# Lag kernels written to memory as eight shifted copies, and residual rows read contiguously

## The edit

`kb_dram` becomes 128 rows (8 time steps by 16 channels) of 32 groups by 128 columns, the layout of `toep`. GpSimd writes each evacuated `kbp` eight times, each copy shifted by one lag, ahead of its fourth link of the chain; ScalarE's four writes go. `toep` is then read in two DMAs over all 128 partitions instead of 16 over 16 partitions each. The host appends the core's own residual rows to `x`, so that `xres` is one read that is contiguous in each partition.

```diff
+XROW = KT * (NTOK + TOK)
...
-    kb_dram = nc.dram_tensor("kb_dram", [NPAIR * 32, LAGS * HD], F32).ap()
+    kb_dram = nc.dram_tensor("kb_dram", [CH, HD, G * P], F32).ap()
...
-        for c0, n, o in ((C_OWN, OWN, 0), (C_OCTX, OCTX, OWN)):
-            sp.dma_start(view(xres, o, [[TOK, KT], [1, n]]), dview(A["x"], c0, [[KT * NTOK, P], [NEAR, KT], [1, n]])).then_inc(sem("xres_in"), 16)
+        sp.dma_start(view(xres, 0, [[1, KT * TOK]]), dview(A["x"], KT * NTOK, [[XROW, P], [1, KT * TOK]])).then_inc(sem("xres_in"), 16)
...
+        def lag_windows(n):
+            pool.wait_ge(sem("kb_evac"), n + 1)
+            for w in range(CH):
+                nc.gpsimd.dma_start(dview(kb_dram, (CH - 1 - w) * HD * G * P + 8 * n * P, [[P, 8], [G * P, HD], [1, P]]),
+                                    kbp[n][:, w * HD:w * HD + P]).then_inc(sem("kb_out"), 16)
+
         pool.wait_ge(sem("chain_ready"), 1)
         for i in range(LINK):
+            if i == LINK - 1:
+                for n in range(4):
+                    lag_windows(n)
...
-        pool.wait_ge(sem("kb_out"), 64)
+        pool.wait_ge(sem("kb_out"), 64 * CH)
         pool.wait_ge(sem("taps"), 2)
-        rk = LAGS * HD
-        for s in range(CH):
-            for par in range(2):
-                nc.gpsimd.dma_start(view(toep, par * P, [[2 * P, NPAIR], [1, P]], 16 * s, 16),
-                                    dview(kb_dram, par * 16 * rk + (CH - 1 - s) * HD, [[rk, 16], [32 * rk, NPAIR], [1, P]])).then_inc(sem("toep_in"), 16)
+        for h in range(2):
+            nc.gpsimd.dma_start(view(toep, h * G // 2 * P, [[1, G // 2 * P]]),
+                                dview(kb_dram, h * G // 2 * P, [[G * P, P], [1, G // 2 * P]])).then_inc(sem("toep_in"), 16)
-        pool.wait_ge(sem("xres_in"), 32)
+        pool.wait_ge(sem("xres_in"), 16)
...
-        pe.wait_ge(sem("toep_in"), 256)
+        pe.wait_ge(sem("toep_in"), 32)
...
         def lags_out(n):
             act.wait_ge(sem("kb_done"), n + 1)
             A_(kbp[n][:, :], B[4 + n % 2][:, 0:LAGS * HD], ACT.Copy).then_inc(sem("kb_evac"), 1)
-            act.wait_ge(sem("kb_evac"), n + 1)
-            nc.scalar.dma_start(dview(kb_dram, n * P * LAGS * HD, [[LAGS * HD, P], [1, LAGS * HD]]), kbp[n][:, :]).then_inc(sem("kb_out"), 16)
...
+    sets.append(np.concatenate([latents[core * OWN:(core + 1) * OWN], context[core * OCTX:(core + 1) * OCTX]]))
```

More of the change, by code:

```diff
@@ L332, in far_in @@
             n = KT * P
-            sp.dma_start(view(xf[i % 2], 0, [[1, n]]), dview(A["x"], KT * NEAR + i * n, [[KT * NTOK, P], [1, n]])).then_inc(sem(f"xf{i % 2}_in"), 16)
+            sp.dma_start(view(xf[i % 2], 0, [[1, n]]), dview(A["x"], KT * NEAR + i * n, [[XROW, P], [1, n]])).then_inc(sem(f"xf{i % 2}_in"), 16)
         def rows_in(g):
@@ L346, in _ @@
         sp.dma_start(kc[:, 0:K_LATE], dview(A["consts"], 0, [[NK, P], [1, K_LATE]])).then_inc(sem("consts_in"), 16)
-        sp.dma_start(view(xW, 0, [[1, KT * NEAR]]), dview(A["x"], 0, [[KT * NTOK, P], [1, KT * NEAR]])).then_inc(sem("xW_in"), 16)
+        sp.dma_start(view(xW, 0, [[1, KT * NEAR]]), dview(A["x"], 0, [[XROW, P], [1, KT * NEAR]])).then_inc(sem("xW_in"), 16)
         chunks(*range(AT_WIN + 1))
@@ L1867, in build_program @@
     nc = bass.Bass("TRN2", target_bir_lowering=False)
-    shapes = {"x": [P, KT * NTOK], "weights": [NCHUNK, P, CHUNK], "params": [P, NV], "bc": [P, 4, Q, HD], "consts": [P, NK], "rows": [3, P, 8 * P]}
+    shapes = {"x": [P, XROW], "weights": [NCHUNK, P, CHUNK], "params": [P, NV], "bc": [P, 4, Q, HD], "consts": [P, NK], "rows": [3, P, 8 * P]}
     ins = {name: nc.dram_tensor(f"in_{name}", s, F32, kind="ExternalInput").ap() for name, s in shapes.items()}
```

## The computation

```python
h = _rmsnorm(x, norm1_g) * (1 + sc1) + sh1
z = h @ w_in                                   # ssm | pool | conv
for direction in (forward, backward):          # 32 groups, 64 complex states each
    bu = einsum('blgh,gph->blgp', ug, b_bar)
    h  = _diag_scan(bu, lam_bar, h0, reverse)
    y += einsum('blgp,ghp->blgh', h, c).real
y = gelu(y); y = y * sigmoid(y @ w_glu + b_glu)
x = x + g1 * (concat([y, y_pool, y_conv]) @ w_out)
h2 = _rmsnorm(x, norm2_g) * (1 + sc2) + sh2
x = x + g2 * ((silu(h2 @ ffn_w1) * (h2 @ ffn_w3)) @ ffn_w2)
```

## Baseline

| | |
|---|---|
| median of 3 runs | 400.08 us (399.77 to 400.62) |
| the profiled execution | 400.12 us; span of its slowest core (core 5) 398.6 us, of the others 392.3 to 395.9 us |
| TensorE busy | 349.6 us (88% of the span) |
| VectorE busy | 220.8 us (55%) |
| ScalarE busy | 119.0 us (30%) |
| GpSimd busy | 61.4 us (15%) |
| chain that ended last | TensorE 74%, VectorE 10%, DMA 7%, issue 4% |
| `toep` reads | 16 of 128 KB, median 9.6 us from issue to landing |
| `kb_dram` writes | 4 of 120 KB, median 2.2 us to landing |
| `xres` reads | 512 KB and 64 KB, 19.9 and 19.3 us to landing |

### Its profile

The page is one execution under the profiler, slowest core; times in us unless marked ns, Lnnn a source line. Parts: engine busy times, 40 slices in busy tenths (PEclk is TensorE's granted clock), DMA queues, the critical chain, the costliest instruction groups (busy, mean ns, idle before and its releaser), DMA issues.

```text
span 398.6 us, 8825 instructions; the slowest of 8 cores (392.3 to 398.6 us)
## 1 busy us (share of the span) xinstructions
PE 349.6 (88%) x3332; PEld 271.7 (68%) x3332; DVE 220.8 (55%) x475; ACT 119.0 (30%) x285; POOL 61.4 (15%) x98
## 2 busy tenths in 40 slices
PE   0384899999997999999976777999999999999994
PEld 0220798865555444465434667899999999999993
DVE  2889999999979898995788641324000000000015
ACT  3330735565723344552050323222000000000024
POOL 2200058342010022031800200630000000000000
PEclk9995799999999999999998898999999999999999
DMA  7999997348827645746999992866778676774001
GB/s 181 320 333 319 342 321 245 89 103 214 246 80 221 205 141 178 265 113 204 111 112 261 283 336 86 288 247 248 275 255 292 247 289 247 298 243 180 2 0 59
DMA packets 17080, 84.47 MB, mean 212 GB/s; under 512 B 3216, under 2 KB 5520, under 8 KB 8336
## 3 DMA queue, kind: packets, MB, share of 16 engines
q1 hardware_dynamic: 14608, 80.28, 61.5%
q0 software_dynamic: 1280, 2.62, 5.7%
q10 hardware_dynamic: 1152, 1.02, 0.8%
HBM read 82.28 MB, written 1.64 MB: 211 GB/s over the span
## 4 chain that ended last, share of the span: by engine, by line
PE 74%; DVE 10%; DMA 7%; issue 4%; ACT 3%; POOL 1%; DVEq 1%; SPq 0%; ACTq 0%; POOLq 0%
PE banks L947 18%; PE banks L958 10%; PE banks L628 9%; DMA ring<-in_weights 4%; PE banks L932 4%; PE banks L586 4%; PE banks L864 4%; PE banks L598 4%; PE banks L511 3%; PE banks L649 3%; DMA xW<-in_x 3%; PE banks L530 2%; PE banks L563 1%; PE banks L887 1%; PE banks L744 1%
## 5 line engine op out<-in xcount | busy, mean ns | idle before, releaser
L947 PE MATMUL banks<-h,ring 128*128 128x144 f32 x576 | 72.0, 286 | 0.0
L947 PEld LDWEIGHTS banks<-h,ring 128*128 128x128 f32 x576 | 71.2, 190 | 0.0
L1703 DVE TENSOR_TENSOR fT<-gs,banks 128x144 f32<-128x144 f32 x18 | 5.5, 304 | 99.2 <-ACT gs L1274 99.2
L628 PE MATMUL banks<-ring,xf 128*128 128x512 f32 x112 | 49.6, 596 | 0.0
L958 PE MATMUL banks<-fT,ring 128*128 128x144 f32 x320 | 40.8, 286 | 0.0
L958 PEld LDWEIGHTS banks<-fT,ring 128*128 128x128 f32 x320 | 39.9, 190 | 0.0
L628 PEld LDWEIGHTS banks<-ring,xf 128*128 128x128 f32 x112 | 20.7, 190 | 23.4 <-issue 23.4
L1274 ACT ACTIVATE gs<-banks 128x144 f32<-128x144 f32 x18 | 5.2, 291 | 99.7 <-PE banks L947 99.7
L511 PE MATMUL banks<-ring,condT 128*2 128x512 f32 x192 | 25.5, 630 | 8.0 <-DMA ring<-in_weights 7.9
L530 PE MATMUL banks<-sq,ones_d 128*128 128x336 f32 x16 | 7.8, 652 | 16.0 <-ACT sq L1130 16.0
L586 PE MATMUL banks<-xW,ring 128*128 128x208 f32 x96 | 19.0, 349 | 0.2 <-ACT xW L1138 0.2
(11 more groups left out here) (258 smaller groups left out, 562.2 us busy)
## 6 DMA issues: line engine op xcount, KB each, us to landing
ring<-in_weights SPq DMA_DIRECT2D x67, 1024.0 KB, 7.3
xf<-in_x SPq DMA_DIRECT2D x7, 512.0 KB, 4.2
toep<-kb_dram POOLq DMA_DIRECT2D x16, 128.0 KB, 9.6
brow<-in_rows SPq DMA_DIRECT2D x3, 512.0 KB, 22.3
xW<-in_x SPq DMA_DIRECT2D x1, 1344.0 KB, 10.2
out_tokens<-res SPq DMA_DIRECT2D x2, 288.0 KB, 2.2
braw<-in_bc SPq DMA_DIRECT2D x1, 512.0 KB, 17.3
cc<-in_bc SPq DMA_DIRECT2D x1, 512.0 KB, 23.9
```

The lines of the kernel that those rows point to most:

```text
L628: last = mm(B[i % 2][:, :], xf[i % 2][:, k, :], w_rows(k), start=(k == 0), stop=(k == KT - 1))
L947: last = mm(B[f % 4][:, TOK * e:TOK * e + TOK], w_tile(i, KT * e + k), h2[:, k, :], start=(k == 0), stop=(k == KT - 1))
```

## Measured

The kernel now needs 1.3% less time.

| | before | after |
|---|---|---|
| median | 400.11 us (399.77 to 400.62, 4 runs) | 394.72 us (394.29 to 396.67, 4 runs) |
| ratio after to before | | 0.9871, 95% interval 0.985 to 0.9891 |
| profiled execution | 400.12 us | 394.58 us |
| spans of the cores | 392.3 to 398.6 us, mean 394.7 | 391.2 to 393.0 us, mean 392.1 |
| TensorE / VectorE / GpSimd busy on the slowest core | 349.6 / 220.8 / 61.4 us | 351.3 / 220.0 / 70.9 us |

The engines do no less work. The slowest core (core 5 before, core 1 after) loses 5.6 us of span, the mean core 2.6 us: before, the slowest core lay 3.9 us above the mean, after it is 0.9 us.

A forecast was written before the change was run, and what follows sets the result against it. The prediction took VectorE and then TensorE, not the Toeplitz read, to pace the kernel around the change. Only half of one TensorE hole counted: 400.1 - 1.4 = 398.7 us, range 396.0 to 400.9.

The forecast's parts named there:

- I count half of it, 1.4 us: TensorE's 2.70 us hole at 231.67 us, taken as waiting for instructions: quieter memory was to save half, 1.4 us.
- the six chunks would be in earlier: SyncE's queue: contiguous residual rows let six weight chunks, 6 MB, start at about 205 and 212 us, landing before 240 us.
- An earlier matrix by itself lets TensorE idle in another place: worth about 0: TensorE before the gather: the 2.71 us wait for the Toeplitz read goes, but VectorE's products still hold it; about 0.
- The added writes: GpSimd: 32 small writes at 0.56 us each, chain step ending near 193 us, 13 us of slack; not on the path.
- The way to slower that the forecast named: GpSimd's writes at 1 us or more, matrix landing after 217 us: about 2.5 us lost, 402.6 us; slower 0.19.

## Looking back

### Why the kernel became faster by four times what was forecast

- **The main cause: TensorE waits less for its own code, because the weight chunks' traffic ends earlier.** Before, its stream of products had two holes in which it waited for no semaphore, behind 25 of the products with the scan states and behind 14 of the GLU's products, 3.0 us together on the mean core and 5.4 us on the slowest. They fall where 6 MB of weight chunks keep the transfer engines up to 99% busy. With the chunks started at 203.1 instead of 212.8 us (means of the cores) the last of them has landed at 231.2 instead of 238.8 us, and the holes are 0.5 us together. Holding only these chunks back, with the rest of the change in place, brought the holes back on all eight cores (4.4 us) and the time to 400.53 us, with a ratio of 1.0048 to the kernel before; no engine waited for the chunks themselves. That it is code that is missing is read from the traces: the holes stand at the same instruction on every core that has them, and in all 52 holes of the six profiled kernels TensorE goes on 0.8 to 1.6 us after a 16 KB packet of the profile's instruction queue has landed.

- **What delays the code is not settled.** The first such packet after TensorE's first state product, the one with which the first hole ends, takes 0.9 to 1.8 us itself over all six kernels, but it starts late: 5.2 us after that product on the mean core before, 3.2 us after the change and 5.7 us with the chunks held back. The Trainium skill, page "DMA: Bandwidth & Descriptors", section "Queues, rings and completion order", says that an engine serves its queues in turn and drains a whole packet, typically 9 to 17 descriptors, before it turns to the next. An estimate by that page: a weight row of 8 KB takes 0.41 us here (38 of them 98% of 16 engine-microseconds), so if each row is one descriptor, code could wait 3.7 to 7.0 us behind one packet; the holes, up to 3.8 us, would fit, but no run here shows that turn-taking itself.

- **"I count half of it, 1.4 us" was the step that failed.** The forecast found this mechanism, as a supposition, and that the six chunks would be in earlier was right. It then took half of the first hole (2.70 us) as the worth of the whole change, a half that no row gave. On the core that was slowest the whole of that hole went. The sum also left out the second hole (2.74 us on the same core), the slower products behind it (18 GLU products in 3.49 us; 18/32 of the 4.08 us that all 32 take without a hole are 2.3 us), and that the time is the slowest core's. That core won 7.6 us in the states, the GLU and the output projection behind it. The mean core won 3.6 us in the states and the GLU, 2.5 us of it holes and 1.1 us products that ran faster, for which no separate cause is shown; it began this stretch 1.0 us later, and behind it nothing changed, so its span fell by 2.6 us. The spans drew together from 392.3 to 398.6 us to 391.2 to 393.0 us.

- **"An earlier matrix by itself lets TensorE idle in another place: worth about 0" was right for the wait and wrong for the change.** On the core that was slowest, TensorE's wait for VectorE's products grew from 1.08 to 5.83 us as the wait for the matrix vanished. With only the residual rows read contiguously, and the matrix read as before, TensorE kept waits for the matrix of up to 3.68 us and the kernel took 395.35 us. But with only the matrix written and read in the new way, and the residual rows still read in many short rows, it took 394.84 us (a ratio of 0.9898 to the kernel before). The forecast gave the early chunks to the contiguous residual rows only. In fact the scattered residual read held SyncE's queue, in which the chunks stand behind it, for 14.1 to 16.7 us only beside the scattered reads of the matrix; without them it held it 5.8 to 9.5 us, and the chunks left at 204.6 us. Either half frees the queue, so their gains do not add.

- **The added writes were as cheap as forecast.** 32 took 18.81 us of GpSimd (0.59 us each; 0.56 forecast), and GpSimd's chain ended 13 us before VectorE asked for it. The way to slower that the forecast named, writes of 1 us each that delay that chain, did not come.

- **About 1 us was given back, and was not forecast.** The residual rows now land while VectorE scans, so GpSimd's two sums run beside it: two VectorE sums took 1.06 and 1.17 us instead of 0.29, and the stretch from VectorE's products of the last far block but two to TensorE's last gather grew from 27.5 to 28.5 us. With only the sums held until after the gather it was 27.5 us again, and the kernel took 394.15 us; a gain in time over the whole change is not shown. The Trainium skill, page "SBUF — State Buffer", section "SBUF: two separate sides", says that VectorE and GpSimd share a pair of ports as an exclusive lock, and that a VectorE operation with two SBUF inputs needs it against a GpSimd operation that reads SBUF; the trace agrees, with 1.06 us in place of 0.29 for such a sum.

### What to carry to other kernels

Look at "issue" holes in the engine that sets the end, on every core: if they stand at the same instruction, end soon after a packet of the instruction queue has landed and the transfer engines are full, try moving bulk prefetch away from that stretch, even where nothing waits for the prefetched data. Price such holes all, and on the slowest core. A DMA of many short rows cost most here through what stood behind it on its queue, and its hold depended on what other short-row traffic was in flight, so that mending either of two such DMAs gave most of the gain. And data that lands early starts its consumer early: see beside whom that consumer will then run.

### What was not expected of the hardware

- With the scattered Toeplitz reads in flight, SyncE took 14.92 us to issue the two scattered residual reads, 576 KB together; beside contiguous Toeplitz reads 9.47 us on the same core; read contiguously, 0.42 us.
- TensorE went on 0.8 to 1.6 us after a 16 KB packet of the instruction queue had landed, in all 52 holes.
- Holding 6 MB of prefetch to 219 us, with no engine waiting for it, cost the whole gain: 400.53 us, with 4.4 us of holes on the mean core.
- Two VectorE sums of 0.29 us took 1.06 and 1.17 us beside GpSimd sums of 1.04 and 1.30 us.
